# Expert blocks: where the weight splits stand on ScalarE and VectorE, and where TensorE's loop closes

### What does this kernel compute?

```python
def expert_block(args):
    tok_blk, e = args
    xb = hf[tok_blk]
    return (jax.nn.silu(xb @ exp_gate[e]) * (xb @ exp_up[e])) @ exp_down[e]

y = lax.map(expert_block, (buf_tok.reshape(n_blocks, MOE_BLOCK), block_expert))
routed = jnp.zeros((N, D), jnp.float32).at[buf_tok].add(
    y.reshape(P, D).astype(jnp.float32) * buf_w[:, None])
```

### What was edited?

On ScalarE and VectorE the two conditions of a block that stand ahead of the sigmoid (the next expert's down weights if block b-1 was a first one; the first half of the gate/up weights if b is) become one: the first half of the gate/up split, now ahead of the output copy. The down split moves to the end of the first block itself, under the condition of the second half of the gate/up split; on ScalarE it then waits for the down product of b-1. On TensorE the loop body begins with both value loads and the token transposes of its block and ends with the gate/up product; the order of TensorE's products is the same as before.

```diff
--- before.py
+++ after.py
@@ -2114,9 +2114,7 @@
                         last = pe.transpose(tp[:, k, :], xg[:, v, k::KC], ident[:, :])
                     last.then_inc(tp_ready, 1)
 
-                def up(b, u):
-                    e = expert_of(pe, b)
-
+                def up(b, u, e):
                     pe.wait_ge(gu_cut, cut(e, 0))
                     pe.wait_ge(x_ready, done(b))
 
@@ -2139,8 +2137,7 @@
                         last = pe.transpose(ht[:, c, :], h[:, c::HC], ident[:, :])
                     last.then_inc(ht_ready, 1)
 
-                def down(b):
-                    e = expert_of(pe, b)
+                def down(b, e):
                     pe.wait_ge(dn_cut, done(e))
                     pe.wait_ge(ht_cut, done(b))
 
@@ -2154,15 +2151,21 @@
                     last.then_inc(y_ready, 1)
 
                 def body(b, q, i):
-                    up(b, q % 2)
-                    transposes(b + 1, (q + 1) % AHEAD, i + 1 + (q + 1) // AHEAD)
+                    e = expert_of(pe, b)
+                    if type(b) is not int or b > 1:
+                        e_down = expert_of(pe, b - 2)
+                    transposes(b, q, i + 1)
+                    if type(b) is not int or b > 1:
+                        down(b - 2, e_down)
                     if type(b) is not int or b:
-                        down(b - 1)
-                    turn(b)
-
-                transposes(0, 0, 1)
+                        turn(b - 1)
+                    up(b, q % 2, e)
+
                 count = blocks(pe, body)
-                down(count - 1)
+                transposes(count, 0, count // AHEAD + 1)
+                down(count - 2, expert_of(pe, count - 2))
+                turn(count - 1)
+                down(count - 1, expert_of(pe, count - 1))
 
             @block.scalar
             def _(act):
@@ -2201,19 +2204,13 @@
 
                 def body(b, q, i):
                     u = q % 2
-                    started = type(b) is not int or b
-                    if started:
+                    e, first = expert_of(act, b), first_of(act, b)
+                    if type(b) is not int or b:
                         cut_ht(b - 1)
+                    with act.If(first > 0):
+                        cut_gu(e + 1, (e + 1) % 2, b, 0)
                     if type(b) is not int or b > 1:
                         output(b - 2, u)
-                    if started:
-
-                        e, first = expert_of(act, b - 1), first_of(act, b - 1)
-                        with act.If(first > 0):
-                            cut_dn(e + 1, (e + 1) % 2, b - 1)
-                    e, first = expert_of(act, b), first_of(act, b)
-                    with act.If(first > 0):
-                        cut_gu(e + 1, (e + 1) % 2, b, 0)
 
                     act.wait_ge(gu_ready, done(b))
                     act.wait_ge(h_ready, done(b - 1))
@@ -2221,6 +2218,7 @@
                     cut_x(b + 1, 1 - u)
                     with act.If(first > 0):
                         cut_gu(e + 1, (e + 1) % 2, b, 1)
+                        cut_dn(e + 1, (e + 1) % 2, b)
                     act.nop()
 
                 cut_x(0, 0)
@@ -2259,12 +2257,9 @@
 
                 def body(b, q, i):
                     u = q % 2
+                    e, first = expert_of(dve, b), first_of(dve, b)
                     if type(b) is not int or b:
                         cut_ht(b - 1)
-                        e, first = expert_of(dve, b - 1), first_of(dve, b - 1)
-                        with dve.If(first > 0):
-                            cut_dn(e + 1, (e + 1) % 2)
-                    e, first = expert_of(dve, b), first_of(dve, b)
                     with dve.If(first > 0):
                         cut_gu(e + 1, (e + 1) % 2, 0)
 
@@ -2276,6 +2271,7 @@
                     cut_x(b + 1, 1 - u)
                     with dve.If(first > 0):
                         cut_gu(e + 1, (e + 1) % 2, 1)
+                        cut_dn(e + 1, (e + 1) % 2)
                     dve.nop()
 
                 cut_x(0, 0)
```

### What did one profiled run look like?

The page is one execution under the profiler, slowest core; times in us unless marked ns, Lnnn a source line. Parts: engine busy times, 40 slices in busy tenths (PEclk is TensorE's granted clock), DMA queues, the critical chain, the costliest instruction groups (busy, mean ns, idle before and its releaser), DMA issues. The chain is left out here.

```text
span 3543.4 us, 56608 instructions
## 1 busy us (share of the span) xinstructions
PE 3010.9 (85%) x15050; PEld 2512.2 (71%) x15051; DVE 1700.1 (48%) x2977; ACT 1411.1 (40%) x2176; POOL 1087.1 (31%) x1245
## 2 busy tenths in 40 slices
PE   7897859996996599665868999999999999999990
PEld 6786749996784477554646888878887788888870
DVE  3200356665771344527624545455456554545436
ACT  2121125555330344421104455445555554555432
POOL 1000010000120001303763444455445544445434
PEclk9998979998997799976988999999999999999995
DMA  3343162444663311241437877787888887788755
GB/s 127 104 160 133 48 195 73 136 141 145 203 190 121 95 66 66 102 132 58 143 99 268 240 222 226 234 246 223 241 248 257 250 267 221 222 239 228 217 123 207
DMA packets 198369, 612.90 MB, mean 173 GB/s; under 512 B 35194, under 2 KB 66818, under 8 KB 168578
## 3 DMA queue, kind: packets, MB, share of 16 engines
q1 hardware_dynamic: 135106, 385.57, 31.8%
q0 software_dynamic: 55216, 186.28, 21.9%
q10 hardware_dynamic: 7952, 39.85, 2.9%
HBM read 442.08 MB, written 169.55 MB: 173 GB/s over the span
## 5 line engine op out<-in xcount | busy, mean ns | idle before, releaser
L101 PE MATMUL exp_gu<-exp_gu_hi,exp_xt_hi 128*128 x1280 | 517.1, 404 | 50.0 <-DVE exp_xt_lo L2253 43.5
L103 PE MATMUL exp_gu<-exp_gu_hi,exp_xt_lo 128*128 x1280 | 503.0, 393 | 0.0
L102 PE MATMUL exp_gu<-exp_gu_lo,exp_xt_hi 128*128 x1280 | 501.3, 392 | 0.0
L2243 DVE TENSOR_TENSOR exp_gu_lo<-exp_raw_gu,exp_gu_hi (+1 forms) x128 | 293.2, 2291 | 291.0 <-ACT exp_gu_hi L2176 288.1
L101 PEld LDWEIGHTS exp_gu<-exp_gu_hi,exp_xt_hi 128*128 128x128 f32 x1280 | 242.5, 189 | 108.3 <-issue 62.7
L2176 ACT ACTIVATE exp_gu_hi<-exp_raw_gu (+1 forms) x128 | 244.7, 1912 | 114.3 <-issue 91.7
L2312 POOL DMA_INDIRECT acc<-exp_out,exp_put_rows x160 | 269.4, 1684 | 50.6 <-issue 46.4
L103 PEld LDWEIGHTS exp_gu<-exp_gu_hi,exp_xt_lo 128*128 128x128 f32 x1280 | 241.8, 189 | 52.5
L2307 POOL COPY exp_put_rows<-moe_rows 128x1 int32 (+1 forms) x160 | 73.9, 462 | 655.1 <-DMA acc<-exp_out,exp_put_rows 653.3
L102 PEld LDWEIGHTS exp_gu<-exp_gu_lo,exp_xt_hi 128*128 128x128 f32 x1280 | 242.3, 189 | 45.7
L101 PE MATMUL exp_y<-exp_dn_hi,exp_ht_hi 128*128 x640 | 264.7, 414 | 5.2 <-DVE exp_ht_lo L2258 5.2
(11 more groups left out here) (338 smaller groups left out, 6450.0 us busy)
## 6 DMA issues: line engine op xcount, KB each, us to landing
exp_raw_gu<-in_exp_gate SPq DMA_DIRECT2D x64, 1024.0 KB, 5.1
exp_raw_gu<-in_exp_up SPq DMA_DIRECT2D x64, 1024.0 KB, 9.3
exp_raw_dn<-in_exp_down SPq DMA_DIRECT2D x64, 1024.0 KB
qt<-qk_out ACTq DMA_DIRECT2D x12, 1024.0 KB
kt<-qk_out ACTq DMA_DIRECT2D x12, 1024.0 KB, 6.0
attn_q_t<-qt SPq DMA_DIRECT2D x24, 512.0 KB, 6.7
attn_k_t<-kt SPq DMA_DIRECT2D x12, 1024.0 KB, 10.4
attn_v_t<-v SPq DMA_DIRECT2D x12, 1024.0 KB, 12.2
```

What stands on the lines that cost most here:

```text
L101: pe.matmul(out, a_hi, b_hi, start=first, stop=False)
L102: pe.matmul(out, a_hi, b_lo, start=False, stop=False)
L103: return pe.matmul(out, a_lo, b_hi, start=False, stop=last)
L2243: dve.tensor_tensor(by_chunk(gu_lo, s, part), raw_chunk(s, part), f32(by_chunk(gu_hi, s, part)), ALU.subtract).then_inc(gu_cut, 1)
```

### What were the times without the change?

| what | value |
|---|---|
| time, median of 3 runs | 3545.26 us (3543.6 to 3545.48) |
| profiled execution: time, span | 3545.03 us, 3543.4 us |
| TensorE busy over the span | 3010.9 us (85%) |
| VectorE, ScalarE, GpSimd busy | 1700.1, 1411.1, 1087.1 us |
| TensorE busy in 2600 to 2650 us | 48.23 of 50 us, granted clock 1.00 |
| DMA engines in 2600 to 2650 us | busy share 0.79, 249 GB/s |

### Faster or slower?

Slower: a run takes 0.62% more time than it did.

The changed kernel takes 3566.56 us (median of 7 runs, 3553.08 to 3581.32), the kernel before in the same sessions 3545.26 us (3539.48 to 3549.0): ratio 1.0062, interval 1.004 to 1.0085. It is slower by 21 us, where 28 us less was forecast.

What follows compares the result with a forecast made beforehand. The prediction took TensorE to bound the experts stage and summed 3545 - 35 (gate/up waits) + 3 (joined splits) + 4 (scatter chain) = 3517 us, range 3497 to 3543, with chances of 0.79 faster, 0.12 within 0.2%, 0.09 slower.

Steps and rivals of the forecast that it cites:

- the charge for this join: VectorE's two split halves, joined at the end of an expert's first block, reach 5 us into the next gate/up product: +3 us.
- The scatter chain: Close to full, with 52.3 us waiting for fresh output; the output copy, some 2 us later, may lose a third: +4 us.
- The 41.6 us ahead of the gate/up product: TensorE's waits in 58 places of the experts stage, put down to the late first weight split; 85% saved, -35 us.
- The block that served as the example: Block where ScalarE's first split started at 2612.53 us, behind the output copy; moved, it would start near 2611.8 us.
- TensorE's loop edge: The moved loop edge and index loads in TensorE's experts loop were expected to stay hidden behind queued products.
- The way to a slower kernel: Later output copy and crowded first block delay scatter and token split 1 us per expert: about 3570 us; slower, chance 0.09.

### Why was the prediction wrong?

- **The main cause of the loss.** The change puts VectorE's down split right behind its second gate/up split, 4.6 us without a gap, and a scatter often lands inside it. GpSimd's small instructions between one scatter-add and the next, a copy of the row numbers and a one-column product, are then held until the split ends (row copy 0.474 to 0.743 us, gate product 0.295 to 0.521 us on average), the chain of scatters grows from about 9.5 to 10.0 us a block against TensorE's 9.36 us, and TensorE waits 69.3 us for output copies that wait for scatters. With the down split back in its old block the changed kernel took 3516.61 us instead of 3566.56; with VectorE's down split cut to an eighth of its columns, and every order and wait kept, 3511.23; with GpSimd's row copy moved out of the chain, 3498.59.
- **The step that failed** was the charge for this join: 3 us, because the two splits fit under the next gate/up product. They do fit, and no TensorE wait for VectorE appeared. But the step priced VectorE only by what waits for its data. The join cost 50 us, through GpSimd, which waits for none of it.
- **The scatter chain** was named, with its slack of 52.3 us of waiting for fresh output, and given 4 us. That treated its length as fixed. At about its old length, 9.55 us a block with the down split put back, it cost TensorE nothing: no TensorE wait for an output copy was left there. Lengthened by 0.5 us of held instructions, it took the whole gain and 21 us more.
- **The 41.6 us ahead of the gate/up product**, put down to the late first gate/up weight split and counted as 35 us of gain, did go, to zero in the trace. The cause was read rightly: in the kernel before nearly all of these waits stand in a block in which VectorE made that split. The size was near as well, where the chain is not in the way: with GpSimd's row copy moved out of the chain in both kernels, the whole change, loop edge and all, gains 41 us (3539.31 to 3498.59). Moving the split in front of the output copy gave 15 us by itself, between the kernel before with TensorE's part of the change alone (3531.89 us) and the changed kernel with the down split put back (3516.61 us); that is net of 17.4 us of new waits behind the down split in its old block.
- **The block that served as the example** was a poor one. Its first split was said to start late because of the output copy and a skipped condition, and to start near 2611.8 us once moved. But its weights landed only at 2613.99 us, 0.16 us before it started, and the profile names that transfer as what it waited for. Such waits are 12 in the kernel before (20.1 us); in the 48 others (88.9 us) it names nothing, which fits the condition. So the estimate held by the common case and not by the one shown.
- **TensorE's loop edge** was said to be hidden and to bring nothing. The kernel before with TensorE's part of the change alone took 3531.89 us, a gain of 14 us: the old edge stood right where TensorE waits for the token split, and the waits behind it fell from 0.89 to 0.36 us on average when it moved. This piece of the 41.6 us was put down to the late split.
- **The way to a slower kernel** that the prediction named, a later output copy and a crowded block, about 3570 us, came near the 3566.56 us by luck. Its sum does not come out: 1 us in each of 64 experts beyond what is saved is 64 us, and 3545 + 64 is 3609 us; on top of the 3517 us of the forecast it is 3581. Its cause is half right. The copy's new place does no harm: put back in front of the split, with the rest of the change kept, the kernel took 3596.45 us, about 20 us of which is time at the lower granted clock. The crowded block is the cause, not by late data but by the hold.

Put on one after another, the parts are -14 us for the loop edge, -15 us for the split in front and +50 us for the joined down split, +21 us in all. They add up because each is the difference to the step before; in another order, or with the row copy out of the chain, the same part is worth something else.

### What carries over to other kernels?

When one bound is removed, compute the next one first: the period of a serial chain (landing to issue plus issue to landing) set against the bound's own work per block tells how much of the saved wait can be had. An instruction that moves can cost time on an engine that never reads its result; before long VectorE instructions with both inputs in SBUF are put back to back, look at what small GpSimd instructions stand in a serial chain, and take out of that chain what can be done earlier. A kernel change of several parts is best run in parts: here two of three were gains.

### What did the runs show of the hardware?

GpSimd's copy of one row number a partition took 0.18 us free and up to 2.30 us. From 1960 to 3400 us, in the kernels before and after, whenever it took more than 0.26 us its end fell within 0.12 us of the end of a VectorE weight split with two inputs in SBUF (in one case 2650.40 against 2650.35). The indirect DMA instruction on GpSimd, 1.60 us in the median for the scatter, took 3.59 us in the kernel before when it began at 2625.99 inside such a split (2625.81 to 2628.10). From 1960 us on, the kernel before has 16 such long ones among 305 scatters and gathers; all began inside a split, and what each took beyond the median was within 0.15 us of what was left of the split. That speaks for the same hold, but no run changed it by itself. The scatter-adds of 512 KB landed in two groups, near 6.5 and near 11.2 us from issue (to the start of the next row copy), with the same means in the kernel before and after; what sets the slow group was not tried. With the output copy put back ahead of the split, TensorE's granted clock fell to its lower level (1.2 GHz) 11 times from 1960 to 3400 us, 10 times within 2.4 us of the end of a TensorE wait of 1.6 to 2.0 us; in the kernel before, whose longest wait there was 1.4 us, it fell once. Such a wait alone does not bring a fall: the changed kernel had 27 over 1.45 us and three falls. Why the changed kernel's own runs spread over 28 us, against 10 us before, stays open too.
